# Prompt attention of one pair of heads, issued between the projection matmuls of the next pair's q, k and v tiles

## The edit

The unit of work is no longer a group of six heads but a **pair** of heads: 9 units a layer, numbered u. The projection tiles of a layer are reordered to q, k, v of unit 0, then q, k, v of unit 1, and so on. While PE does the three tiles of unit u, the attention of unit u-1 is issued at k-steps 0 and 4 of each of these tiles: scores of both heads and the k transposes in the q tile, the v transposes and the first head's probability transposes in the k tile, the value products and the second head's transposes in the v tile. The attention of the last unit follows its tiles alone. All its PSUM results lie in `misc`, none in `acc`. `a_qk`, `a_v`, `a_ktok` and `a_vtok` have two slots of a unit each. The scores of the two heads now alternate head by head (partitions 0 to 63, then 64 to 127), where before one head's came all before the next one's. The new cache rows of the prompt leave in one DMA for k and one for v of each unit, with runs of 128 elements where there were 384; SP issues them behind the weight tiles of the unit, and the sample tokens' rows (8 for k, 8 for v) at the end of each group. The sums done are the same.

The diff, cut; the lines taken out are those of the listing above:

```diff
@@ weights_of
-            return w.rearrange("(k p) n -> p k n", p=P)[:, :, t.pos * P:(t.pos + 1) * P]
+            col = t.pos // 9 * 9 + t.pos % 3 * 3 + t.pos % 9 // 3 if t.name == "a_in" else t.pos
+            return w.rearrange("(k p) n -> p k n", p=P)[:, :, col * P:(col + 1) * P]
@@ pe_tile
-                if k == 3 and between is not None:
-                    between()
+                if between is not None and k in between:
+                    between[k]()
@@ MixA.sp
+                def prompt_rows(u):
...
+                    for c, copied, src, out in ((0, a_kcopy, a_ktok, a_kout), (1, a_vcopy, a_vtok, a_vout)):
+                        sp.wait_ge(copied, U + 1)
+                        if g == 0:
+                            sp.dma_start(new_p[a, 0].rearrange("i c h d -> i c (h d)")[:, c, hc], src[:, u % 2, QT - 1, :]).then_inc(out, 16)
                         else:
+                            sp.dma_start(new_p[a, 0].rearrange("(i r) c h d -> i r c (h d)", r=QT)[:, :, c, hc], src[:, u % 2, :, :]).then_inc(out, 16)
+                for u in range(NU + 1):
+                    if u < NU:
+                        for p in range(3 * u + 2, 3 * u + 5):
+                            sp_weights(sp, WeightTile("a_in", l, p))
+                    if u >= 1:
+                        prompt_rows(u - 1)
+                        if u % PAIRS == 0:
+                            sample_rows(u // PAIRS - 1)
@@ MixA.pe
+                def scores(u):
+                    pe.wait_ge(a_rope, 2 * U + 2)
+                    if U >= 1:
+                        pe.wait_ge(a_ptc, 2 * U)
+                        pe.wait_ge(a_ocopy, 2 * U)
+                    for b in range(QT):
+                        for s in range(2):
...
+                def turn_k(u):
+                    pe.wait_ge(a_masked, 2 * U + 1)
...
+                def turn_v(u):
+                    pe.wait_ge(a_masked, 2 * U + 2)
+                    pe.wait_ge(evac_done, base["a_in", l] + 3 * u + 3)
...
+                def turn_p(u, s):
+                    pe.wait_ge(a_probs, H + 1)
+                    if s == 0:
+                        pe.wait_ge(a_kcopy, U + 1)
+                    else:
+                        pe.wait_ge(a_ptc, H)
...
+                def values(u, s):
+                    pe.wait_ge(a_ptc, H + 1)
+                    pe.wait_ge(a_vcopy, U + 1)
...
+                for u in range(NU + 1):
+                    prev = u - 1
+                    if u == NU:
+                        scores(prev)
+                        turn_k(prev)
+                        turn_v(prev)
+                        turn_p(prev, 0)
+                        values(prev, 0)
+                        turn_p(prev, 1)
+                        values(prev, 1)
+                        break
+                    for c in range(3):
+                        t = WeightTile("a_in", l, 3 * u + c)
...
+                        elif u >= 1 and c == 0:
+                            between = {0: lambda: scores(prev), 4: lambda: turn_k(prev)}
+                        elif u >= 1 and c == 1:
+                            between = {0: lambda: turn_v(prev), 4: lambda: turn_p(prev, 0)}
+                        elif u >= 1:
+                            between = {0: lambda: (values(prev, 0), turn_p(prev, 1)), 4: lambda: values(prev, 1)}
@@ MixA.act
+                for u in range(NU + 1):
+                    for c in range(3):
+                        if u < NU:
+                            t = WeightTile("a_in", l, 3 * u + c)
+                            act_split(act, WeightTile("a_in", l, t.pos + 2))
...
+                        if u >= 1 and c == 0:
+                            probs(u - 1, 0)
+                            probs(u - 1, 1)
+                            copy_k(u - 1)
+                        elif u >= 1:
+                            copy_pt(u - 1, c - 1)
+                        if u < NU and c < 2:
                             act.wait_ge(acc_ready, t.n + 1)
...
@@ MixA.dve
+                for u in range(NU + 1):
+                    for c in range(3):
+                        if u < NU:
+                            dve_split(dve, WeightTile("a_in", l, t.pos + 2))
...
+                        if u >= 1 and c == 0:
+                            masked(u - 1, 0)
+                            masked(u - 1, 1)
+                            copy_q(u - 1)
+                        elif u >= 1 and c == 1:
+                            copy_v(u - 1)
+                        elif u >= 1:
+                            copy_o(u - 1, 0)
+                            copy_o(u - 1, 1)
...
                         dve.wait_ge(acc_ready, t.n + 1)
```

More of the change, by code:

```diff
@@ L358, in step @@
                     first = p == 0 and isinstance(q, int)
[L359 removed]
+                    between = {3: lambda: pe_norm_bcast(pe, m)} if p == 1 and isinstance(q, int) else None
                     pe_tile(pe, t, act_hi, act_lo, k_ready=(xg_ready, 8 * split_no[m]) if first else None, between=between)
@@ L673, in build_step @@
         a_layers = [l for l in layers if l % 3 == 0]
-        K_ITEMS = [(g, b) for g in range(NG) for b in range(QT + 1) if g > 0 or b >= QT - 1]
+        UNITS_A = [(g, p) for g in range(NG) for p in range(PAIRS)]
+        NU = len(UNITS_A)
         def units_of(g, batch):
@@ new lines, in values @@
+                def values(u, s):
+                    g, p = UNITS_A[u]
+                    U = NU * n + u
+                    H = 2 * U + s
+                    pe.wait_ge(a_ptc, H + 1)
+                    pe.wait_ge(a_vcopy, U + 1)
+                    hc = head_rows(s)
+                    for b in range(QT):
+                        prev = g == 0 and b > 0
+                        out = misc[2 + s][:, b * HD:(b + 1) * HD]
+                        if prev:
+                            nc.tensor.matmul(out, a_pt[:, 1, b, :], a_vtok[:, u % 2, b - 1, hc], start=True, stop=False)
+                        last = nc.tensor.matmul(out, a_pt[:, 0, b, :], a_vtok[:, u % 2, b, hc], start=not prev, stop=True)
+                    last.then_inc(a_pv, 1)
@@ L794, in pe @@
[L794 to L823, removed]
-                                                        a_qk[r, PAIRS + h // 2, cols(g, b - 1)], start=True, stop=True)
-                        last.then_inc(a_scores, 1)
@@ L839, in values @@
-                    def values(h):
-                        H = 6 * G + h
-                        pe.wait_ge(a_ptc, H + 1)
-                        if H >= 2:
-                            pe.wait_ge(a_ocopy, H - 1)
-                        hc = slice(h * HD, (h + 1) * HD)
-                        for b in range(QT):
-                            prev = g == 0 and b > 0
-                            out = misc[h % 2][:, b * HD:(b + 1) * HD]
-                            if prev:
-                                nc.tensor.matmul(out, a_pt[:, 1, b, :], a_vtok[:, b - 1, hc], start=True, stop=False)
-                            last = nc.tensor.matmul(out, a_pt[:, 0, b, :], a_vtok[:, b, hc], start=not prev, stop=True)
-                        last.then_inc(a_pv, 1)
@@ L853, in pe @@
-                    for i in range(HG + 2):
-                        if i < HG:
-                            scores(i)
-                        if 1 <= i <= HG:
-                            turn(i - 1)
-                        if i >= 2:
-                            values(i - 2)
-                pe.wait_ge(a_qcopy, 7 * 3 * (n + 1))
+                pe.wait_ge(a_qcopy, 3 * NU * (n + 1))
                 pe.wait_ge(a_ocopy, 18 * (n + 1))
@@ L1196, in prompt_cols @@
             return buf[:, f, 0:SEQ].rearrange("p (i b) -> p b i", b=QT)
-        K_OUT = [16 * sum(DEC_B if b == QT else 1 for g, b in K_ITEMS if g < before) for before in range(NG + 1)]
         mixers[0] = MixA
```

301 lines of the change are left out of this document (156 added, 145 removed).

## What the kernel has to compute

```python
qkv = (h @ w_in).reshape(B, T, N_GROUPS_A, 3, HG_A, HD_A)
for g, (window, dil) in enumerate(((128, 1), (512, 4), (2048, 16))):
    q = rope(qkv[:, :, g, 0], pos)
    k = rope(qkv[:, :, g, 1], pos)
    v = qkv[:, :, g, 2]
    o, lse = dilated_window_prompt(q, k, v, window, dil)     # prompt: banded softmax attention inside blocks
    ...                                                      # sample tokens: attention over cached keys
    nbuf = stack([k[:, T - keep:], v[:, T - keep:]], axis=2) # new cache rows, an output
o = concat over g of o * softmax over g of lse
return o @ w_out
```

## The kernel as it stood

| | us |
|---|---|
| median of 3 runs | 3426.49 |
| lowest, highest | 3426.15, 3427.86 |
| span of the profiled execution | 3424.1 |

### Profiler output for the unedited kernel

How to read it: one execution, slowest core, us unless ns; L and a number is a source line. 1 busy time by engine, 2 the same in 40 slices (tenths; PEclk the granted TensorE clock), 3 DMA queues, 4 the chain that set the end, 5 groups by cost and what they waited for, 6 DMA issues and landing times.

```text
span 3424.1 us, 55496 instructions
## 1 busy us (share of the span) xinstructions
PE 3185.5 (93%) x23266; PEld 3026.9 (88%) x23266; DVE 1492.3 (44%) x2092; ACT 924.3 (27%) x1639; POOL 670.1 (20%) x558
## 2 busy tenths in 40 slices
PE   7999889999999888898999993999999999899998
PEld 6888579999999888887999993999998895799997
DVE  4344234333576444434533347434354442343333
ACT  3344322222333111112222221222233443232221
POOL 2000222222310022211411142222220001232213
PEclk9788899999999788887999995999997888999999
DMA  3123523333323000022343330433331235333342
GB/s 98 37 70 108 181 74 113 122 124 121 104 74 88 14 1 1 1 60 70 98 130 122 122 113 25 134 124 122 122 108 37 70 110 147 106 103 126 119 127 87
DMA packets 431660, 317.87 MB, mean 93 GB/s; under 512 B 17181, under 2 KB 417998, under 8 KB 429143
## 3 DMA queue, kind: packets, MB, share of 16 engines
q1 hardware_dynamic: 421751, 277.52, 26.6%
q0 software_dynamic: 9728, 37.75, 3.5%
HBM read 299.94 MB, written 71.68 MB: 109 GB/s over the span
## 4 chain that ended last, share of the span: by engine, by line
PE 88%; DVE 6%; ACT 2%; DMA 1%; issue 1%; POOL 1%; SPq 0%; POOLq 0%; ACTq 0%; DVEq 0%
PE acc L204 65%; PE acc L887 2%; PE acc L819 2%; PE misc L850 1%; PE misc L874 1%; PE misc L1504 1%; PE misc L833 1%; PE misc L1410 1%; PE acc L924 1%; PE acc L1508 1%; PE acc L1537 1%; PE acc L1536 1%; PE acc L1442 1%; PE misc L1496 1%; PE acc L1539 1%
## 5 line engine op out<-in xcount | busy, mean ns | idle before, releaser
L204 PE MATMUL acc<-act_hi,w_hi 128*128 128x272 f32 x3840 | 808.3, 292 | 19.7 <-DVE act_lo L248 8.3
L204 PE MATMUL acc<-act_lo,w_hi 128*128 128x272 f32 x3840 | 801.0, 290 | 0.0
L204 PE MATMUL acc<-act_hi,w_lo 128*128 128x272 f32 x3840 | 800.2, 290 | 0.0
L189 DVE TENSOR_TENSOR w_lo<-w_raw,w_hi 128x1024 fp32r<-128x1024 f32 (+1 forms) x366 | 586.4, 1602 | 315.8 <-ACT w_hi L182 314.4
L204 PEld LDWEIGHTS acc<-act_hi,w_hi 128*128 128x128 f32 x3840 | 608.8, 191 | 23.9 <-issue 9.7
L204 PEld LDWEIGHTS acc<-act_lo,w_hi 128*128 128x128 f32 x3840 | 609.0, 190 | 0.0
L204 PEld LDWEIGHTS acc<-act_hi,w_lo 128*128 128x128 f32 x3840 | 607.9, 190 | 0.0
L182 ACT ACTIVATE w_hi<-w_raw 128x1024 fp32r<-128x1024 f32 (+1 forms) x366 | 387.0, 1057 | 738.2 <-PE acc L204 670.0
L204 PE MATMUL acc<-h_hi,w_hi 128*128 128x272 f32 x2048 | 425.0, 289 | 0.0
L204 PE MATMUL acc<-h_lo,w_hi 128*128 128x272 f32 x2048 | 422.3, 287 | 0.0
L204 PE MATMUL acc<-h_hi,w_lo 128*128 128x272 f32 x2048 | 421.9, 287 | 0.0
(11 more groups left out here) (332 smaller groups left out, 3284.8 us busy)
## 6 DMA issues: line engine op xcount, KB each, us to landing
w_raw<-mlp_w SPq DMA_DIRECT2D x256, 512.0 KB, 4.0
new_a_kv_s<-cache_a_kv SPq DMA_DIRECT2D x128, 381.0 KB, 4.4
s_kv<-cache_a_kv POOLq DMA_DIRECT2D x40, 768.0 KB, 5.7
w_raw<-a_w_in SPq DMA_DIRECT2D x54, 512.0 KB, 4.1
w_raw<-b_w_in SPq DMA_DIRECT2D x32, 512.0 KB, 4.1
w_raw<-a_w_out SPq DMA_DIRECT2D x16, 576.0 KB, 4.7
s_kv<-cache_a_kv POOLq DMA_DIRECT2D x32, 192.0 KB, 3.9
new_a_kv_s<-cache_a_kv SPq DMA_DIRECT2D x16, 372.0 KB, 4.3
```

Of the source, the lines that this page charges most:

```text
L189: nc.vector.tensor_tensor(w_lo[:, t.slot, 0:t.kt, :], w_raw[:, t.raw, 0:t.kt, :], w_hi[:, t.slot, 0:t.kt, :].bitcast(F32), ALU.subtract).t ...
L204: last = nc.tensor.matmul(acc[:, t.first % 2, s, 0:HALF], w[:, t.slot, k, :], a[:, k, s * HALF:(s + 1) * HALF], start=(k == 0 and i == 0), ...
```

## Expected

Bound: attention stretches with handoff waits and low clock, no engine at its limit. Removing 266.3 us and adding back 177.8 gives -88.5: 3424.1 to 3335.6, plus 2.4 for the median: 3338 us, range 3306 to 3378.

## On the chip

Run time went down by 3.3%.

The changed kernel takes 3315.07 us (median of four runs, 3314.02 to 3316.6) against 3427.18 (four runs): a ratio of 0.9673, with a 95% interval from 0.966 to 0.9686. The forecast was 3338, with a range of 3306 to 3378. The profiled execution has a span of 3312.2 us, 111.9 less than before.

A forecast was written before the change was run, and what follows sets the result against it.

The forecast's parts named there:

- The clock: In the 24 projection tiles after the first unit, the granted clock stays near 1.00; under 0.9 would show it wrong.
- The slower rival: Clock falls in interleaved tiles, 157 us a layer if always low; about 3480 us at 45% low; chance 0.05.
- the scores: PE's score matmuls of two heads, priced at 3.0 us a unit in group 0 and 3.3 in groups 1 and 2.
- half of 3 us: Sign of being wrong: a unit's scores on PE taking only half their forecast price.
- scores in row pairs: Neighbouring scores on alternating partition halves overlap and cost half: 25 us less in all, 3313 us; chance 0.15.
- The other insertions: Transposes and value products put between dense matmuls: 0.132 us each, 49 a unit in group 0, 34 in the others.
- The wait for v's copy: PE waits for DVE's v copy in group 0: 0.85 us in each of three units, 2.6 us a layer.
- The slacks of 0.3 and 0.4 us in groups 1 and 2: Margins by which DVE's v copy (0.3) and ACT's second-head probability copy (0.4) are ready before PE asks.
- the rival in which the chain ends last in every unit: PE waits for ACT's or DVE's copies in all 16 units: at 2 us each +32, about 3370 us; chance 0.12.
- The last unit: Attention of a layer's last unit, with no tiles to hide behind, at low clock: 16.8 us.
- SP's sample rows: Sample row DMAs at group ends delay a weight tile 2 to 4 us; PE loses some 1 us, twice a layer.
- POOL's loads: Cache loads start at the last evacuation, fill five slots in about 17 us, just in time; cost put at nothing.

The follow-up runs named there:

- e1: The changed kernel with the scores of a pair issued head after head again, the old order; 3336.61 us (0.9737).
- e3: The changed kernel with DVE's copy of v ahead of the weight split of the k step instead of behind it; 3304.77 us (0.9644).
- e8: e5 plus 26 dense filler matmuls, which nothing reads, in the last unit of each attention layer; 3311.9 us (0.9665).
- e9: e5 with POOL's third to fifth cache load waiting until the prompt's new cache rows have landed; 3297.48 us (0.962).
- e6: The changed kernel with the work of k-step 4 moved to k-step 0, so one insertion a tile; 3404.05 us (one run).
- e7: The kernel before, with only the scores of two heads issued together, alternating between the halves of the partitions; 3406.86 us (0.9937).
- e5: The changed kernel with v copied before the split, sample rows issued behind the next weight tile, ACT's k copy between the heads' exponentials; 3299.22 us (0.9623).
- e10: e9 plus 22 dense filler matmuls, which nothing reads, in the last unit; 3311.23 us (0.9659).

## Review

### Why the prediction held, point by point

**The clock (right).** It was to be near 1.00 in the 24 covered tiles: of the eight units of a layer, seven are at 1.00 in layer 0 and all eight in layer 3. The slower rival, a clock that falls beside inserted work, happened for about 4 us of layer 0's first unit and nowhere else:

```profile
77.00:78.00 1.00, 0.59 (x6) 0.62 (x6) 0.26 (x2) 0.98 (x3) 0.00 (x0) 1.00 0.00 0
78.00:79.00 1.00, 1.00 (x11) 1.00 (x11) 0.41 (x1) 0.98 (x2) 0.00 (x0) 0.87 0.41 108
79.00:80.00 1.00, 1.00 (x6) 1.00 (x7) 0.97 (x3) 0.57 (x1) 0.00 (x0) 0.50 0.75 191
```

It comes behind the 1.45 us that PE waited for v, and makes the first unit 1.7 us longer than the second, of which 0.1 is wait. But the length of the wait does not decide it. In layer 3 PE waits a little longer at the same place, and the clock stays at 1.00:

```profile
2516.61 0.41 PE L854 MATMUL misc<-a_vtok,a_pt 128*128 128x64 f32 x2 [1.47 <-DVE a_vn L1121]
```

```profile
2499.56:2526.65 27.09, 25.62 (x222) 25.15 (x221) 15.69 (x26) 15.72 (x34) 0.00 (x0) 1.00 0.30 83
```

And in e1 the clock fell for some 3 us, behind 3.35 us of scores in layer 3, in a unit in which PE had no idle at all; in the nine other units with such scores it did not:

```profile
2613.47:2640.58 27.11, 27.11 (x195) 26.55 (x195) 13.64 (x23) 13.35 (x31) 0.00 (x0) 0.94 0.28 78
```

So the clock rival was not empty. It came in small doses, and the runs do not show what decides where. The forecast also said that nowhere would PE idle for a us; it did in group 0.

**The term that was mis-sized: the scores.** The forecast took the full price, 3.0 and 3.3 us a unit, because the rows that existed had it. They cost 1.76 and 2.16 with their seams, not far from the "half of 3 us" that the prediction had named as a sign of being wrong. That is 1.24 x 3 + 1.14 x 5 = 9.4 us a layer, 18.8 in both, of the 23.4 between the forecast's span of 3335.6 and 3312.2. It was the rival "scores in row pairs", with 25 us and a chance of 0.15. That was too low for what was already known: the diff changed the order of the matmuls, and no row of before spoke against it. This rival's 3313 is 2 us from the median; that it is so near is luck, since it takes the other terms as forecast and these nearly cancel. The result lies in the stated range because the range took in this rival.

**The other insertions** cost a little less than 0.132 us each. In the second unit, 26.98 less 1.35 of wait, 18.12 of tiles and 1.76 of scores leaves 5.75 us for 49, 0.117 each; in group 1, 24.48 - 18.12 - 2.16 = 4.2 for 34, 0.124. Together 3.7 us a layer less.

**The wait for v's copy (right in place, too small).** Forecast 0.85 us in three units, measured 1.45, 1.35 and 1.35: the scores being shorter, PE asks 1.24 us sooner, and the chain through DVE and ACT shortens by less. With the long scores of e1 the waits are 0.99, 0.81 and 0.81. Together the waits are 1.6 us a layer more than forecast, and in layer 0 the fall of the clock in the first unit adds another 1.6. With v copied first (e3), 0.2 to 0.3 us is left of each wait, and the clock stays up.

**The slacks of 0.3 and 0.4 us in groups 1 and 2** held but for one unit, that behind the sample rows (0.88 us), so the rival in which the chain ends last in every unit did not come, though PE was 1.1 us faster.

**The last unit** was put at 16.8 us and took 15.82 (16.05 in layer 3). **SP's sample rows** were to cost 2 us a layer; in group 2 it was 1.1, released where the forecast put it, with ACT waiting 6.6 us for `w_raw`, and in group 1 nothing was seen.

Layer 0: 9.4 + 3.7 + 1.0 + 0.9 less, 3.2 more, so 11.8 us less than forecast. Layer 3, where the clock did not fall, comes to some 13.5 in the same way. Together that is 25.3 us, where the whole difference is 23.4; the other 2 us lie outside these stretches and were not looked for. **POOL's loads** were put at nothing, which was right for this kernel. e8 and e9 show that they hold up the cache rows, and in e8 with these the sample tokens, once the last unit is faster.

### What to carry to other kernels

Small dependent matmuls cost least inside dense ones, in pieces, with enough dense work between two steps to pay for the handoff (half a tile, 3 us, here); a wait that is left can cost more than its length, since the clock may go with it (each time after 2.4 to 2.8 us in e6, in one of six cases after 1.33 to 1.47). Where a change also alters the order in which small matmuls use the halves of the partitions, price that by itself. And before a stage is made faster, ask what its successor waits for: here late transfers ate the last unit's gain.

### What the runs showed of the hardware that was not expected

- Score matmuls with 64 contraction rows that alternate between partitions 0 to 63 and 64 to 127 take 1.76 us for 28 instead of 3.0, and 2.23 for 16 instead of 3.32. The 16 that read every fourth token are dearer in either order: 0.14 us each against 0.063, and 0.21 against 0.11. In e7 the alternating 16 take 2.23 us at full clock and 2.24 at half, the 28 1.83 and 3.36.
- Of the changed kernel's six waits of 1.33 to 1.47 us beside dense work, one, of 1.45 us, was followed by some 3 us at 0.50; after the longest, of 1.47, the clock stayed at 1.00. In e1 it fell once with no wait before it.
- 26 dense matmuls, 3.3 us, spread over a stretch of 12 us with PE busy for 10.5, held the clock at 1.00 where it had been 0.62, and it was still up after 2 us and more in which PE idled.
- The 256 KB of v's last rows landed 8.8 us after their issue beside five cache loads of 768 KB (e5), and 2.8 with three of these issued later (e9, e10); the 864 KB of the sample mask took 4.7 us in e5, 8.5 and 9.9 in the other two.
- Small additions to PE's program made untouched stages some 12 us longer, beside 18 more instruction loads there.
